# Hybrid-head diffusion layers: gate rows stored in runs of 32, a shorter wait ahead of the up-projection, and a table of ranks

## Chip, cores and metric

One Trainium2 chip, eight cores. Each core runs the same program on its own sample of the batch; there is no exchange between cores. The metric is the device time of the slowest core in microseconds (us). The engines of a core are TensorE (PE; PEld is its weight load), VectorE (DVE), ScalarE (ACT), GpSimd (POOL, or PoolE) and SyncE (SP); each works through its own list of instructions in order, and they meet at semaphores. SP and POOL also issue the DMAs.

## The reference

Two layers over 2048 latent tokens and 256 context tokens of width 1024 for each sample; the second layer does not update the context. In short:

```python
mod = silu(c) @ w_ada[l] + b_ada[l]            # six vectors: shift, scale, gate, twice
sh1, sc1, gt1, sh2, sc2, gt2 = split(mod, 6)   # modc likewise, from c_ctx, for the context
h = rms_norm(x, g_pre_mix) * (1 + sc1) + sh1
q, k, v, cv, cgt, sb, scg, su = split(h @ w_in)
a = latent_window_attention(rope(q), rope(k), v, kc, vc, sink)  # band of 128, context keys, a sink
cf = silu(layer_norm(dwconv31(cv * sigmoid(cgt)) + b))
s = sb * dwconv3(scg * su)
y = concat(rms_norm(a), rms_norm(cf), rms_norm(s)) @ w_out
x = x + gt1 * rms_norm(y, g_post_mix)
u = dwconv3(rms_norm(x) * (1 + sc2) + sh2) @ w_up)
x = x + gt2 * rms_norm((silu(u_gate) * u_val) @ w_down, g_post_ffn)
```

## The kernel before

**Tiles.** Tokens are 18 blocks of 128 (16 latent, 2 context) and, for the mixer, five tiles: T = 0 to 3 of 512 latent tokens, T = 4 the 256 context tokens, in layer 0 alone. So the mixer has five tiles in layer 0 and four in layer 1. The streams x and ctx lie in DRAM and pass through three buffers XT; normed blocks go to XN, are transposed on PE and lie, modulated, in HT (channels by tokens).

**Stages of a layer.** The w_ada blocks give the modulation MODC, of which `ab` (VectorE) makes scales and shifts AB and the gates GC. `proj` is the combined input projection, over eight blocks of w_in in two buffers WIN, for half of the tokens and then the other half. The mixer's chains are `scores`, `exps` and `values` (attention; its last step for head group c of tile T is `za`), `conf` and `conf_norm` (`conv` to `zc` 4 and 5), `short` (`zc` 6 and 7), `gnorm` (the group norms, ending in `zn`), and `tail`: the w_out pass `wo`, then `finish` (`post`: squares on ACT, the scale on POOL, and on VectorE the multiplication by that scale and by the gate row GB; then `residual` on POOL, `norm`, and `transposes` with the `ht` and `hd` copies). The feed-forward part goes over two halves of the tokens: `ffn_up` runs over 22 pairs of gate and value channels, each in three segments of some 384 tokens (six groups of eight matmuls a pair, on four PSUM banks), with three buffers for w_up; each group is followed by `taps` (one pass on ACT, two on VectorE), each pair by `gated` (silu on ACT, the product `gt` on POOL). `ffn_down` needs all of w_down, which comes in two loads `wdn` behind the last `wo` and behind `gt` of pairs 2 and 5.

**Memory.** One tile BIG holds nearly everything, in turns. The feed-forward buffers for w_up, taps and rows lie where w_in, keys, values, the short-convolution gates and part of the attention's buffers lay; w_down lies over w_out, the mixer's outputs Z and part of the queries; the products GT lie over the rest of the queries, the convolution inputs and their diagonal matrices. In layer 0 the buffers of the late w_ada blocks lie within w_out's place, so w_out's load waits for the last of these blocks. The w_ada blocks of layer 1 come during layer 0's mixer through the two WIN buffers, and the first w_up loads follow the last of them.

**Order.** `stage_order()` (lines 159 to 825) writes the order of all engines at once. Every stage is a chain that yields what its next step needs (engine, events, sometimes an extra delay) and then places it with an estimated time. `weave()` always takes the chain with the lowest sum of estimated start, rank and delay; `spawn(chain, rank)` sets the rank in us, lower going first. `TR = -0.1` serves the tail, `AR = 0.1` layer 1's w_ada blocks, and `short` has 0.2. The estimates only decide the order: on the chip each engine keeps its order and waits on semaphores.

**Gate rows.** The gates GC lie as 128 partitions by 32 columns (two gates, two streams, eight chunks of 128 channels). `gc_out` (L1616) stores them to a small array in DRAM, and `gates` (L1622) loads two rows of it, spread over all partitions, into GB, once for `post` of the mixer and once for that of the feed-forward part. SP waits for the store to land before GB's load, and issues tile loads and stores in the same order. In layer 0 `gc_out` comes when the last late w_ada block is through; in layer 1 it follows the transposes of the first token groups.

**From mixer to feed-forward.** Before `ffn_up` the program chain waits (in the planner) for the last tile's `pv` (the product with the values), `conv`, `za` 3, `zc` 7 and the group norms `zn` 3, 5 and 7; then comes `ffn_from` on POOL, which makes POOL wait for them before it writes GT; then `ffn_up`, with 0.3 us of delay on each step.

Lines named below: PE's matmuls are L980 and transposes L998, ACT's passes L1148, VectorE's L1296 to L1304, POOL's scale L1509 and residual L1574, the loads of w_ada L1528, w_in L1550, w_out L1563, w_up L1585, w_down L1590.

Of the kernel before, what the change touches and what calls it, by code (L numbers as in the profile page):

```python
# [153 lines left out]
TR = -0.1  # L154
AR = 0.1
# [6 lines left out]
def stage_order():  # L162
# [168 lines left out]
    def transposes(gid, group, us, which, banks, rank=0.0):  # L331
        for k in range(8):
# [3 lines left out]
            spawn(ht(gid, k, f, group, which), rank)  # L336
# [19 lines left out]
    def win_loads(l):  # L356
# [7 lines left out]
        if l + 1 < DEPTH:  # L364
            yield from ada_rest(l + 1, "win", 6, range(24), [], AR)

    def proj(l, half):
# [70 lines left out]
        for bi, (kind, idx, ch0) in enumerate(BLOCKS):  # L438
            if kind in ("qk", "kv"):
                for ci in range(2 if kind == "qk" else 1):  # L440
                    c = idx + ci
                    for g in groups:
# [4 lines left out]
                        else:  # L447
                            it = yield from job("pj", bi, g, c, ci, lambda n: ("rotm", n, 1))
                            spawn(rope(it))
# [61 lines left out]
    def conf(l, nT):  # L511
        yield "PE", [("roped", l, c, g) for c in range(5) for g in (0, 1)]
        for T in range(nT):
# [11 lines left out]
            spawn(conf_norm(l, T))  # L525
# [52 lines left out]
    def scores(l, nT):  # L578
        for T in range(nT):
            isctx, N, q0 = tgeom(T)  # L580
            packs = att_packs(T)
            for c in range(4):
                held = [None] * len(packs)
                spawn(values(l, T, c, packs, held))
                for ki, (entries, edges) in enumerate(packs):
# [8 lines left out]
                    spawn(exps(l, T, c, ki, bk, pt, w))  # L594
# [20 lines left out]
    def post(l, u, i, w, yb, final, y, t1, normed):  # L615
# [9 lines left out]
        for hf in range(2):  # L625
# [3 lines left out]
            spawn(residual(u, hf, t1[hf]), TR)  # L629
# [10 lines left out]
    def finish(l, u, i, w, yb, final, y, t1, t, gid):  # L640
        if gid is not None:
            spawn(norm(u, t, ("res", u, 1), gid), TR)
        yield from post(l, u, i, w, yb, final, y, t1, gid is not None)

    def tail(l, nT):
        yield "PE", [("proj", l, 1)]
        for T in range(nT):
# [6 lines left out]
            for t, i in enumerate(group):  # L654
# [8 lines left out]
                spawn(finish(l, u, i, 0, 2, False, y, (4, 5), t, gid), TR)  # L663
            spawn(transposes(gid, group, us, 1, (2, 3), TR), TR)

    def mixer(l):
        nT = 5 if l < DEPTH - 1 else 4
        spawn(scores(l, nT))
        spawn(conf(l, nT))
        spawn(short(l, nT), 0.2)  # L670
        spawn(tail(l, nT), TR)
# [22 lines left out]
    def ffn_up(l, half, banks):  # L694
        ta, tb, segs, width = ffn_geom(l, half)
        for p in range(NFF):
# [15 lines left out]
            spawn(gated(l, half, p, (p % 2) * 2, width, len(segs)))  # L712
# [11 lines left out]
    def gated(l, half, p, ub, width, ns):  # L724
        yield "ACT", [("tap2", l, half, p, 0, si) for si in range(ns)]
        step("silu", ("ACT", act(width), ("silu", l, half, p)), l=l, half=half, p=p, ub=ub, width=width, ns=ns)
        yield "POOL", [("silu", l, half, p)] + [("tap2", l, half, p, 1, si) for si in range(ns)] + ([("down", l, 0)] if half else [])
# [49 lines left out]
    def program():  # L777
        for l in range(DEPTH):
            nT = 5 if l < DEPTH - 1 else 4
            if l == 0:  # L780
# [7 lines left out]
                spawn(ada_rest(0, "late", 5, range(8, 24), [("tr", (0, "pre", 1), 7)], 0.0))  # L788
# [14 lines left out]
            u_last = [("zn", l, last, ch) for ch in (3, 5, 7)]  # L803
            yield "PE", [("pv", l, last, 3, len(att_packs(last)) - 1), ("conv", l, last, 1), ("za", l, last, 3), ("zc", l, last, 7)] + u_last
            step("ffn_from", ("POOL", 0.1, ("ffn_from", l)), l=l, nT=nT)
            spawn(wdn_loads(l))
            spawn(gates_after(l, nT))
            yield from behind(ffn_up(l, 0, (0, 1, 4, 5)), 0.3)
# [8 lines left out]
            if l + 1 < DEPTH:  # L817
                spawn(rope_load(l + 1))
                spawn(setup(l + 1), 3.0)

# [18 lines left out]
def emit(known):  # L839
# [20 lines left out]
    with st:  # L860
# [22 lines left out]
        GCS = [sb("GC%d" % i, [128, 32], F32) for i in range(2)]  # L883
        STAT = sb("STAT", [128, 64], F32)
# [87 lines left out]
        def pe_program(pe):  # L972
# [136 lines left out]
            def up(l, half, p, gv, seg, f, f_free, up, **_):  # L1109
                c0, n = seg[0:2]  # L1110
                free(f_free)
# [176 lines left out]
        def dve_program(dve):  # L1288
# [22 lines left out]
            def ab(l, part, key):  # L1311
# [7 lines left out]
                if part == 1:  # L1319
# [3 lines left out]
                    i.then_inc(*mark("gc", l))  # L1323

# [176 lines left out]
        def pool_program(pool):  # L1501
# [74 lines left out]
            def ffn_from(l, nT):  # L1576
                w.wait_ge(*after("za", l, nT - 1, 3))
                for ch in (3, 5, 7):
# [215 lines left out]
```

## Time and profile before

| | us |
|---|---|
| median of three runs | 2064.53 (2063.34 to 2066.08) |
| profiled execution | 2083.83 |
| its span, core 5, the slowest | 2082.3 |
| spans of the eight cores | 2059.3 to 2082.3 |
| PE busy | 1817.1 (87%) |
| DVE, ACT, POOL busy | 1108.3, 987.3, 617.8 |
| mean granted clock of TensorE, by core | 0.943 to 0.950 |

All rows are of core 5 unless another is named; times count from the start of its span. In a row of a timeline the bracket tells how long the engine had stood idle before the operation and what ended this; "issue" stands where it waited for nothing that the profile shows. SPq and POOLq are the DMA issues of these engines. A row of a window gives the stretch, its length, for each engine the busy time and the number of instructions, then the clock granted to TensorE as a share of full speed, the mean busy share of the DMA engines and the rate that they moved.

### The profile page before, as it was taken

The numbers are of one execution on the slowest core, as the hardware profiler recorded it, in microseconds if no ns is written. First come the engines' busy times: TensorE is split into PE (matmuls) and PEld (weight loads), VectorE is DVE, ScalarE is ACT, GpSimd is POOL, SyncE is SP. The second block draws the span as 40 slices with busy tenths as digits, with TensorE's granted clock in tenths as the row PEclk, the third lists the DMA queues.
The fourth block names the chain that finished last, engine by engine and source line by source line (L and its number), as shares of the span: only waits on it lengthen the run. The fifth ranks groups of instructions, "written<-read, shape, count | busy, mean of one in ns | idle before, by whom it ended". The sixth has DMA issues, their size and how long they took to land.

```text
span 2082.3 us, 34566 instructions; the slowest of 8 cores (2059.3 to 2082.3 us)
## 1 busy us (share of the span) xinstructions
PE 1817.1 (87%) x11290; PEld 922.1 (44%) x11290; DVE 1108.3 (53%) x2206; ACT 987.3 (47%) x1783; POOL 617.8 (30%) x598
## 2 busy tenths in 40 slices
PE   1598995898778999999999589988889799999997
PEld 1253442443434554455544244434434455445543
DVE  2214152565567883289942313456647688228841
ACT  2533453676554553355542322567775455125531
POOL 1113121333233333333323202112334233334332
PEclk9898997998889999999999789999989999999998
DMA  9657368535449533243423854032223943326521
GB/s 176 144 92 145 62 61 93 133 101 132 97 128 160 92 62 83 90 94 70 71 53 102 60 103 71 11 64 79 82 84 101 180 80 54 92 91 122 83 56 75
DMA packets 57070, 194.12 MB, mean 93 GB/s; under 512 B 14144, under 2 KB 14528, under 8 KB 54848
## 3 DMA queue, kind: packets, MB, share of 16 engines
q0 software_dynamic: 25056, 106.05, 32.7%
q1 hardware_dynamic: 31840, 85.87, 13.4%
q8 instruction: 95, 1.56, 0.3%
q14 instruction: 79, 0.65, 0.1%
HBM read 262.25 MB, written 35.68 MB: 143 GB/s over the span
## 4 chain that ended last, share of the span: by engine, by line
PE 66%; DMA 10%; DVE 7%; ACT 6%; issue 5%; another core or an unknown queue 3%; POOL 2%; DVEq 0%; POOLq 0%; ACTq 0%; SPq 0%
PE psf L980 65%; DVE BIG L1304 5%; DMA BIG<-wada 3%; DMA BIG<-wup 3%; ACT BIG L1148 3%; DMA BIG<-win 2%; ACT TMP L1148 1%; ACT HT L1148 1%; PE psf L998 1%; POOL STAT L1509 1%; DMA BIG<-wout 1%; DVE TMP L1304 1%; ACT XN L1148 1%; DMA XT<-x 0%
## 5 line engine op out<-in xcount | busy, mean ns | idle before, releaser
L980 PE MATMUL psf<-HT,BIG 128*128 128x386 bf16 (+5 forms) x4960 | 910.2, 345 | 60.7 <-DMA BIG<-win 24.5
L980 PE MATMUL psf<-BIG 128*128 128x512 bf16 (+9 forms) x3590 | 735.4, 371 | 75.9 <-ACT BIG L1148 29.6
L980 PEld LDWEIGHTS psf<-HT,BIG 128*128 128x128 bf16 x4960 | 487.4, 99 | 470.2 <-issue 95.4
L1304 DVE SCALAR_TENSOR_TENSOR BIG<-psf,VEC,BIG 128x448 f32<-128x448 f32 (+5 forms) x968 | 573.1, 625 | 98.5 <-ACT BIG L1148 69.8
L980 PEld LDWEIGHTS psf<-BIG 128*128 128x128 bf16 (+2 forms) x3590 | 303.4, 101 | 483.3 <-issue 207.9
L1148 ACT ACTIVATE BIG<-psf,VEC 128x384 f32<-128x384 f32 (+2 forms) x484 | 282.5, 587 | 280.7 <-PE psf L980 275.5
L1148 ACT ACTIVATE TMP<-psf 128x512 f32<-128x512 f32 (+1 forms) x156 | 92.0, 590 | 385.3 <-PE psf L980 382.8
L1148 ACT ACTIVATE BIG<-psf 128x512 bf16<-128x512 f32 (+2 forms) x362 | 197.9, 585 | 132.6 <-PE psf L980 131.6
L1598 POOL TENSOR_TENSOR BIG<-BIG 128x1152 bf16<-128x1152 bf16 (+1 forms) x88 | 197.0, 2239 | 165.6 <-DVE BIG L1304 165.6
L1509 POOL TENSOR_TENSOR STAT<-STAT,NHALF 128x1 f32<-128x1 f32 x138 | 88.4, 644 | 530.5 <-DVE STAT L1301 520.6
L1574 POOL TENSOR_TENSOR XT<-XT,TMP 128x512 f32<-128x512 f32 x136 | 176.7, 1318 | 67.1 <-DVE TMP L1304 67.0
L1296 DVE TENSOR_TENSOR STAT<-STAT 128x1 f32<-128x1 f32 x68 | 11.9, 175 | 265.2 <-ACT TMP L1148 265.2
L1148 ACT ACTIVATE BIG<-BIG 128x1152 bf16<-128x1152 bf16 (+3 forms) x124 | 120.1, 968 | 22.8 <-DVE BIG L1304 20.6
L1585 POOL DMA_DIRECT2D BIG<-wup x88 | 51.7, 588 | 253.5 <-PE psf L980 243.6
L1304 DVE SCALAR_TENSOR_TENSOR TMP<-psf,STAT,GB 128x512 f32<-128x512 f32 x136 | 95.8, 746 | 41.6 <-POOL STAT L1509 37.5
L1148 ACT ACTIVATE HT<-psf,AB 128x512 bf16<-128x512 bf16 (+1 forms) x116 | 82.4, 740 | 65.4 <-DVE AB L1317 32.7
L998 PE MATMUL psf<-IDENT,XN 128*128 128x128 bf16 x560 | 57.5, 237 | 40.7 <-ACT HT L1148 22.1
L1148 ACT ACTIVATE XN<-XT 128x1024 bf16<-128x1024 f32 x70 | 73.4, 1050 | 24.6 <-POOL XT L1574 7.3
L1550 POOL DMA_DIRECT2D BIG<-win x32 | 18.0, 564 | 194.4 <-PE psf L980 188.2
L1301 DVE TENSOR_SCALAR STAT<-STAT 128x1 f32<-128x1 f32 x138 | 20.9, 152 | 102.7 <-ACT XN L1148 95.6
L980 PE MATMUL psf<-BIG,ONESB 128*64 128x512 bf16 (+3 forms) x496 | 74.1, 322 | 0.0
L980 PE MATMUL psf<-CCB,BIG 128*128 128x2 bf16 x768 | 25.8, 164 | 52.1 <-DMA BIG<-wada 45.3
(78 smaller groups left out, 1012.9 us busy)
## 6 DMA issues: line engine op xcount, KB each, us to landing
BIG<-wup POOLq DMA_DIRECT2D x88, 512.0 KB, 5.7
xs_scratch<-XT SPq DMA_DIRECT2D x52, 512.0 KB, 2.6
XT<-xs_scratch SPq DMA_DIRECT2D x51, 512.0 KB, 3.7
BIG<-wada POOLq DMA_DIRECT2D x40, 512.0 KB, 7.5
XT<-x SPq DMA_DIRECT2D x32, 512.0 KB, 5.9
BIG<-win POOLq DMA_DIRECT2D x32, 512.0 KB, 6.3
BIG<-wdn POOLq DMA_DIRECT2D x4, 2816.0 KB, 25.9
out<-XT SPq DMA_DIRECT2D x16, 512.0 KB, 2.6
```

The costliest lines, as they stand in the source:

```text
L980: return pe.matmul(out, lhsT, rhs, start=start, stop=stop, skip_group_check=True)
L998: i = pe.transpose(psb[f][:, t * 128:(t + 1) * 128], XN[:, t, k * 128:(k + 1) * 128], IDENT[:])
L1148: return act.activation(out=out, in_=in_, func=func, **kw)
L1296: return dve.tensor_tensor(out=out, in0=in0, in1=in1, op=op)
L1301: return dve.tensor_scalar(out=out, in0=in0, scalar1=s1, scalar2=s2, op0=op0, op1=op1)
L1304: return dve.scalar_tensor_tensor(out=out, in0=in0, scalar=s, in1=in1, op0=op0, op1=op1)
L1509: return pool.tensor_tensor(out=out, in0=in_, in1=NHALF[:, 0:1], op=ALU.pow)
L1550: pool.dma_start(out=WIN[buf][:, :, :], in_=wv).then_inc(*landed("win%d" % buf, l, half, bi))
L1574: pool.tensor_tensor(out=x, in0=x, in1=TMP[t1][:, :], op=ALU.add).then_inc(*mark("res", u, hf))
L1585: pool.dma_start(out=WUP[p % 3][:, :, :], in_=wuv).then_inc(*landed("wup%d" % (p % 3), l, half, p))
L1598: pool.tensor_tensor(out=GT[:, p, 0:width], in0=CROW[ub][:, 0:width], in1=CROW[ub + 1][:, 0:width], op=ALU.mult).then_inc(*mark("gt", l, h ...
```

## The change

Three things. **Gate rows:** VectorE transposes GC by blocks of 32 by 32 into a new tile GCT behind `ab` (in layer 1 after layer 0's store has landed), and SP stores GCT in four DMAs of 32 rows with 32 consecutive floats each, instead of one DMA with single floats. **Up:** the program chain waits ahead of `ffn_up` for `pv`, `za` 3 and `zc` 7 of the last tile only; the matmuls of pair 0 of the first half wait for `za` 3 and `zc` 7 on PE. `ffn_from` becomes a chain of its own on POOL, behind `conv`, `za` 3 and `zc` 4 to 7, and each `gt` is placed behind it. **Ranks:** a table RANK takes the place of TR, AR and of ranks written at the calls, with other values.

```diff
-TR = -0.1
-AR = 0.1
+RANK = {"ht": -0.08, "rope": 0.06, "conf norm": 0.1, "values": 0.0, "exps": 0.0, "residual": 0.8, "norm": -0.12, "finish": -0.1,
+        "tail ht": -0.11, "transposes": 0.0, "scores": 0.0, "conf": -0.01, "short": 0.24, "tail": -0.11, "late": -0.52,
+        "next": 0.1, "up": 0.56, "gated": 0.05}
...
-            spawn(ht(gid, k, f, group, which), rank)
+            spawn(ht(gid, k, f, group, which), rank + RANK["ht"])
...
-            yield from ada_rest(l + 1, "win", 6, range(24), [], AR)
+            yield from ada_rest(l + 1, "win", 6, range(24), [], RANK["next"])
...
-                            spawn(rope(it))
+                            spawn(rope(it), RANK["rope"])
...
-            spawn(conf_norm(l, T))
+            spawn(conf_norm(l, T), RANK["conf norm"])
...
-                spawn(values(l, T, c, packs, held))
+                spawn(values(l, T, c, packs, held), RANK["values"])
...
-                    spawn(exps(l, T, c, ki, bk, pt, w))
+                    spawn(exps(l, T, c, ki, bk, pt, w), RANK["exps"])
...
-            spawn(residual(u, hf, t1[hf]), TR)
+            spawn(residual(u, hf, t1[hf]), RANK["residual"])
...
-            spawn(norm(u, t, ("res", u, 1), gid), TR)
+            spawn(norm(u, t, ("res", u, 1), gid), RANK["norm"])
...
-                spawn(finish(l, u, i, 0, 2, False, y, (4, 5), t, gid), TR)
-            spawn(transposes(gid, group, us, 1, (2, 3), TR), TR)
+                spawn(finish(l, u, i, 0, 2, False, y, (4, 5), t, gid), RANK["finish"])
+            spawn(transposes(gid, group, us, 1, (2, 3), RANK["tail ht"]), RANK["transposes"])
-        spawn(scores(l, nT))
-        spawn(conf(l, nT))
-        spawn(short(l, nT), 0.2)
-        spawn(tail(l, nT), TR)
+        spawn(scores(l, nT), RANK["scores"])
+        spawn(conf(l, nT), RANK["conf"])
+        spawn(short(l, nT), RANK["short"])
+        spawn(tail(l, nT), RANK["tail"])
...
-            spawn(gated(l, half, p, (p % 2) * 2, width, len(segs)))
+            spawn(gated(l, half, p, (p % 2) * 2, width, len(segs)), RANK["gated"])
...
-        yield "POOL", [("silu", l, half, p)] + [("tap2", l, half, p, 1, si) for si in range(ns)] + ([("down", l, 0)] if half else [])
+        yield "POOL", [("silu", l, half, p), ("ffn_from", l)] + [("tap2", l, half, p, 1, si) for si in range(ns)] + ([("down", l, 0)] if half else [])
...
-                spawn(ada_rest(0, "late", 5, range(8, 24), [("tr", (0, "pre", 1), 7)], 0.0))
+                spawn(ada_rest(0, "late", 5, range(8, 24), [("tr", (0, "pre", 1), 7)], RANK["late"]))
...
-            u_last = [("zn", l, last, ch) for ch in (3, 5, 7)]
-            yield "PE", [("pv", l, last, 3, len(att_packs(last)) - 1), ("conv", l, last, 1), ("za", l, last, 3), ("zc", l, last, 7)] + u_last
-            step("ffn_from", ("POOL", 0.1, ("ffn_from", l)), l=l, nT=nT)
+            spawn(ffn_from(l, nT))
+            yield "PE", [("pv", l, last, 3, len(att_packs(last)) - 1), ("za", l, last, 3), ("zc", l, last, 7)]
-            yield from behind(ffn_up(l, 0, (0, 1, 4, 5)), 0.3)
+            yield from behind(ffn_up(l, 0, (0, 1, 4, 5)), RANK["up"])
...
+    def ffn_from(l, nT):
+        yield "POOL", [("conv", l, nT - 1, 1), ("za", l, nT - 1, 3)] + [("zc", l, nT - 1, ch) for ch in (4, 5, 6, 7)]
+        step("ffn_from", ("POOL", 0.1, ("ffn_from", l)), l=l, nT=nT)
...
+        GCT = sb("GCT", [128, 32], F32)
...
+                if p == 0 and half == 0:
+                    w.wait_ge(*after("za", l, last_T[l], 3))
+                    w.wait_ge(*after("zc", l, last_T[l], 7))
...
+                    w.wait_ge(*after("gc", l))
+                    if l > 0:
+                        w.wait_ge(*after("gates", l - 1))
+                    dve.transpose(GCT[:], GCS[l % 2][:]).then_inc(*mark("gct", l))
...
-                for ch in (3, 5, 7):
-                    w.wait_ge(*after("zn", l, nT - 1, ch))
+                for ch in (4, 5, 6, 7):
+                    w.wait_ge(*after("zc", l, nT - 1, ch))
...
-                w.wait_ge(*after("gc", l))
-                sp.dma_start(out=d_g[l].rearrange("a (k p) -> p a k", p=128),
-                             in_=GCS[l % 2][:].rearrange("p (a k) -> p a k", k=8),
-                             allow_slow_non_contiguous=True).then_inc(*landed("gates", l))
+                w.wait_ge(*after("gct", l))
+                rows = d_g[l].rearrange("a (k j r) -> j (a k) r", j=4, r=32)
+                for j in range(4):
+                    sp.dma_start(out=rows[j], in_=GCT[32 * j:32 * j + 32, :]).then_inc(*landed("gates", l))
```

## Rows read from the trace of the kernel before

**Rows 1.** The page: busy time of the engines; the chain that ended last, by engine.

```profile
PE 1817.1 (87%) x11290; PEld 922.1 (44%) x11290; DVE 1108.3 (53%) x2206; ACT 987.3 (47%) x1783; POOL 617.8 (30%) x598
...
PE 66%; DMA 10%; DVE 7%; ACT 6%; issue 5%; another core or an unknown queue 3%; POOL 2%; DVEq 0%; POOLq 0%; ACTq 0%; SPq 0%
```

**Rows 2.** Windows: stretch, length; busy PE, PEld, DVE, ACT, POOL; PEclk, DMA share, GB/s.

```profile
325.00:350.00 25.00, 14.42 (x105) 6.29 (x105) 3.53 (x8) 6.47 (x13) 1.08 (x2) 0.65 0.77 116
...
575.00:600.00 25.00, 12.69 (x57) 5.95 (x56) 13.97 (x33) 12.39 (x25) 5.80 (x8) 0.67 0.32 111
...
700.00:725.00 25.00, 25.00 (x153) 14.76 (x152) 21.42 (x39) 13.96 (x23) 10.32 (x7) 1.00 0.45 75
...
1200.00:1225.00 25.00, 20.75 (x74) 8.29 (x75) 1.39 (x2) 3.80 (x7) 1.05 (x2) 0.77 0.79 158
...
1550.00:1575.00 25.00, 17.87 (x104) 7.85 (x105) 8.36 (x16) 11.41 (x21) 2.98 (x4) 0.66 0.28 74
```

**Rows 3.** DMA issues of the whole run: count, size of each, median us to landing.

```profile
gates<-GC SPq DMA_DIRECT2D x2, 16.0 KB, 48.1
...
GB<-gates SPq DMA_DIRECT2D x4, 1024.0 KB, 7.8
...
xs_scratch<-XT SPq DMA_DIRECT2D x52, 512.0 KB, 2.6
...
BIG<-wup POOLq DMA_DIRECT2D x88, 512.0 KB, 5.7
```

**Rows 4.** Timeline, layer 0, core 5: start, us, engine, operation [idle before].

```profile
295.83 0.38 SPq L1618 DMA_DIRECT2D gates<-GC  x1
...
308.08 0.58 POOL L1563 DMA_DIRECT2D BIG<-wout  x1 [0.61 <-POOL BIG L1554]
...
329.01 0.43 PE L980 MATMUL psf<-BIG 128*64 128x256 bf16 x2 [14.14 <-issue]
...
343.24 2.29 PE L980 MATMUL psf<-BIG 128*128 128x512 bf16 x5 [5.23 <-DMA BIG<-wout]
...
354.43 1.41 DVE L1304 SCALAR_TENSOR_TENSOR TMP<-psf,STAT,GB 128x512 f32<-128x512 f32 x2 [3.33 <-DMA GB<-gates]
```

**Rows 5.** Timeline of core 0, the same place.

```profile
340.72 4.85 PE L980 MATMUL psf<-BIG 128*128 128x512 bf16 x11 [23.20 <-DMA BIG<-wout]
```

**Rows 6.** Timeline, start of layer 1, core 5.

```profile
1163.70 0.38 SPq L1618 DMA_DIRECT2D gates<-GC  x1
...
1200.09 16.86 PE L980 MATMUL psf<-HT,BIG 128*128 128x512 bf16 x64 [20.31 <-DMA BIG<-win]
...
1221.11 4.42 PE L980 MATMUL psf<-HT,BIG 128*128 128x512 bf16 x10 [4.17 <-DMA BIG<-win]
```

**Rows 7.** DMA of two stretches: 1206 to 1225 in all; layer 1's w_out.

```profile
DMA packets 864, 3.67 MB, mean 193 GB/s; under 512 B 96, under 2 KB 96, under 8 KB 736
...
BIG<-wout POOLq DMA_DIRECT2D x1, 2048.0 KB, 15.7
```

**Rows 8.** Timeline, end of layer 0's mixer.

```profile
561.95 0.42 DVE L1296 TENSOR_TENSOR BIG<-psf,BIG 128x256 bf16<-128x256 f32 x1 [0.61 <-ACT BIG L1148]
...
563.22 1.13 POOL L1585 DMA_DIRECT2D BIG<-wup  x2
...
595.97 2.67 PE L980 MATMUL psf<-HT,BIG 128*128 128x385 bf16 x8
```

**Rows 9.** Timeline, end of layer 1's mixer.

```profile
1568.67 6.53 PE L980 MATMUL psf<-BIG 128*128 128x512 bf16 x16 [3.45 <-DVE BIG L1304]
```

**Rows 10.** Timeline, up-projection of both layers.

```profile
663.15 5.16 PE L980 MATMUL psf<-HT,BIG 128*128 128x385 bf16 x20 [7.65 <-DMA BIG<-wup]
...
1645.91 4.30 PE L980 MATMUL psf<-HT,BIG 128*128 128x385 bf16 x14 [10.44 <-DMA BIG<-wup]
```

**Rows 11.** Windows, the two mixers between these places.

```profile
362.00:563.00 201.00, 173.84 (x1464) 84.48 (x1460) 114.34 (x225) 132.26 (x265) 61.15 (x67) 0.91 0.47 114
...
1225.00:1560.00 335.00, 302.78 (x2052) 138.56 (x2050) 171.90 (x279) 200.79 (x388) 85.01 (x82) 0.97 0.26 64
```

## The prediction

> **What bounds the kernel now.** I read the page first: TensorE (PE) is busy for 87% of core 5's span, and the chain that ended last, which lies on PE for 66% and on DMA for 10% [rows 1]. So the question is where PE stands still. The 25-us windows answer it: in the steady part of the up-projection PE is busy 25.00 of 25 us, but four other places are thin: 14.42 us near 325, 12.69 near 575, 20.75 near 1200 and 17.87 near 1550, each at a granted clock of 0.65 to 0.77 [rows 2]. Then I read, in the timeline, what ended the idle time in each.
>
> The first place is layer 0's mixer. SyncE starts the store of the gates at 295.83. After it PE stands 14.14 us with no wait that the profile shows ("issue"), then 5.23 us for w_out, whose load was started at 308.08; then VectorE waits 3.33 us for the gate rows GB with the first `post` [rows 4]. The store is 16 KB and takes 48.1 us (median of two), while stores of 512 KB take 2.6 us [rows 3]. Core 0 has no "issue" gap but waits 23.20 us for w_out instead [rows 5]: it is one loss, which shows at two places.
>
> The second place is the start of layer 1. The same store starts at 1163.70; behind it PE waits 20.31 us for a block of w_in, until 1200.09, and 4.17 us for a later block [rows 6]. The third and fourth are the ends of the two mixers: in layer 0 the last attention tile leaves VectorE at 561.95, and the first up group starts only at 595.97 [rows 8]; in layer 1 PE waits 3.45 us for the last group norm [rows 9].
>
> **Part 1: the gate rows.** Removed: a store of 2 x 2048 runs of one float. Added: on VectorE one wait and one 32-by-32 block transpose of 128x32; on SyncE four stores of 32 runs of 128 B each. The transpose has no row; two `post` passes over 128x512, sixteen times its size, take 1.41 us [rows 4], so it costs 0 to 0.7 us, once a layer, and I take 0.4. It stands behind `ab` on VectorE, while PE has conv and scores queued: nothing on the path. SyncE issues four times 0.3 us instead of once; behind it stand GB's load and, in layer 1, tile loads. The store: 48.1 us over 4096 runs is 11.7 ns a run, so 128 runs cost 1.5 us beside a fixed 2.6 (the 512-KB store): 4 us; if the four stores went one after the other, 10.4. Either is far from late: GB needs 4 + 7.8 us from 295.8 [rows 3], thus 308, or 314, and the first `post` stands at 354.43, some 332 in the new order.
>
> Layer 0 gets back 14.14 + 5.23 us of PE waiting. The next late thing is w_out itself: its load started at 308.08, and layer 1's, with nothing beside it, took 15.7 us [rows 7], so 323.8; PE would come to it at 343.24 - 19.4 = 323.9. New wait 0 to 3 us. GB's 3.33 lies on VectorE, where the row's scale may come in a little later than VectorE fell idle: 0 to 3.3, I take 2.5, near the row. Clock: 14.42 busy us at 0.65 would be 9.4 at full clock, at most 5.0; I take 4, since the tail chain runs there as well. Together **26** (17, if w_out is late by 3 and the clock and GB give little; 28).
>
> Layer 1 gets back 20.31 + 4.17 = 24.5, and of the clock (20.75 us at 0.77, at most 4.8) 3. But what was spread now meets: the rope table (1 MB), a tile ahead (0.5), GB (1), two tiles (1) and the block of w_in (0.5), 4 MB from 1163.6 on. After the store was through, this kernel moved 193 GB/s [rows 7]: 4 MB take 21 us, until 1184.5, and PE needs the block at 1200.09 - 20.31 = 1179.8. If PoolE's queue (table, then w_in: 1.5 MB) gets half of that rate, the block is there after 3.0 MB, at 1179. So a new wait of 0 to 4.7, I take 2.5, halfway; the block behind it 1 more. Together **24** (16 to 29: the low end if both blocks come 4 later and the clock gives nothing). The Trainium skill, "DMA: Bandwidth & Descriptors", section "Queues, rings and completion order", says that each DMA engine takes turns between its queues packet by packet: by that the block comes at 1179, not at 1184.5, and the sum would be 2.5 us better.
>
> **Part 2: up waits for attention.** Removed: `ffn_up` no longer follows the last tile's group norms (zn) and conv; PE waits in the first group for za 3 and zc 7 alone. Added: `ffn_from` is a chain of PoolE, which waits for conv, za and zc 4 to 7, and every `gt` comes behind it. Layer 0: attention is through at 562, but the w_up loads are issued only at 563.22 (they follow the last w_ada block) and land 5.7 us later [rows 3], so up starts near 570 instead of 595.97 [rows 8]. From 575 to 600 PE idles 12.31 us, VectorE 11.03 [rows 2]. One up group costs PE 25.00/153 x 8 = 1.31 us and VectorE 21.42/153 x 8 = 1.12: VectorE has room for 9.8 groups, 12.9 us of PE. The clock (12.69 at 0.67) adds at most 4.2. Of these 16.5 I take **11**, since the taps share VectorE and ScalarE with the context tile's chain. Queued behind a blocked `ffn_from` on PoolE are the rstd and residual steps of the last tiles and later w_up loads; `gt` of pair 0 is needed only when pair 2 writes its row, two pairs of six groups after the start (12 x 1.31 = 16 us), so zc has that long. Layer 1: its w_up blocks lie ready, 7.13 us of PE are idle between 1550 and 1575, and 17.87 busy us at 0.66 hold at most 6.1 of slow clock [rows 2]; the 3.45 of rows 9 are the piece that goes for certain. I take **7** (2 to 13). What is late next is w_up behind the two loads of w_down: PE waits 7.65 and 10.44 us there [rows 10]. Up arriving earlier does not shrink these; closer w_down issues could add 5 each, more distance could take 5. I take zero.
>
> **Part 3: ranks.** They change the order in which the planner places steps, nothing else: `residual` from -0.1 to 0.8, `late` 0 to -0.52, `up` 0.3 to 0.56, the others by at most 0.1. The trace cannot show the new order. Its reach: in the two mixers, between the places above, PE idles 201 - 173.84 = 27.2 and 335 - 302.78 = 32.2 us [rows 11], in pieces, over nine tiles. One fifth either way is 12 us; all shifts but one are smaller than one `post` pass of 0.7 us, and nothing says which way they fall: **0, from -12 to +12**.
>
> **Sum.** 26 + 24 + 11 + 7 = 68 us of 2083.83, the profiled execution: 2015.8. The median of the runs is 2064.53, a factor of 0.9907: **1997 us**.
>
> **Rivals.**
> A: the tails give nothing: up groups sit in PE's order ahead of the last tiles' steps, or w_down's blocks come closer and PE waits in the up stage instead. For: 10.44 us are lost there already. Against: VectorE has 11 us free. 18 us less: 2015.
> B: in the "issue" gap PE stands for a reason of its own, and the gap stays wherever the store goes. Against: it ends at 329, within the store's 48.1 us, and core 0 loses the same time on w_out. 14 us less: 2011. The Trainium skill, "Runtime: NRT & Kernel Launch", section "Instruction fetch mechanics", calls the cost of going on to the next block of instructions mostly hidden; by that the gap would not be a fetch held up by the store, and this rival would hold. The 14.14 us beside the store speak against it.
> C: the change doesn't do what it says: runs of 128 B still hold the queues half as long. Half of 50 us is lost: 2022. Against: the cost goes with the runs, and there are 32 times fewer.
> D: the ranks pay: a fifth of 59.4 us: 1985.
> E, the other side: the ranks cost. The planner places each engine's steps by estimated times and the engines keep that order; if residuals placed later hold XT and the transposes, each tile of the mixer stalls PE once more. Nine tiles idle 6.6 us each now; from 7.6 us more each, more than twice that, the 68 are gone: 2064 and above. Shifts under 0.9 us speak against it.
>
> **How the numbers follow.** Forecast 0.68, A 0.10, B 0.05, C 0.04, D 0.08, E 0.05. The range takes A to D and the bounds of the parts (the unknowns add up to some 19 us when they fall independently): 1978 to 2024. A measurement of this kernel tells 0.2% from no change, so within that lies only a narrow part of E: faster 0.95, same 0.02, slower 0.03.
>
> **What would show it.** Right: the gates' store lands within 10 us; no "issue" gap after it, w_out waited for under 4 us; at layer 1's start a wait for w_in of under 7 us; the first up group near 570 minus the 26 us; the clock at 0.9 or more in the four windows. Wrong: a long landing again (C), the gap without the store (B), longer w_up waits than 7.65 and 10.44 (A), mixers with clearly more or less idle than 59 us (E, D).

## The result, and the profile after

| | before | after | forecast |
|---|---|---|---|
| runs, us | 2064 (median; 2059.9 to 2066.1) | 1984.6 and 1987.3 | 1997 (1978 to 2024) |
| ratio of the runs | 1 | 0.9624 [0.9597, 0.9652] | 0.967 |
| profiled execution, us | 2083.83 | 1987.34 | |

The ratio is worth 77.6 us of 2064; the two profiled executions lie 96.5 us apart, because that of before was 20 us above its median. Differences of stages against before are therefore some 20 us too large in sum; those among the kernels after it are not. Two more executions of the kernel after took 2212.2 and 2253.5 us, with a granted clock of 0.81 to 0.85 on cores 0 to 3 against 0.96 to 0.97 on the others; such executions are left out of all ratios and medians here.

The page of the kernel after: span, busy engines, DMA packets, the chain that ended last.

```profile
span 1985.8 us, 34587 instructions; the slowest of 8 cores (1964.2 to 1985.8 us)
...
PE 1792.3 (90%) x11290; PEld 919.0 (46%) x11290; DVE 1116.1 (56%) x2208; ACT 985.1 (50%) x1785; POOL 613.0 (31%) x598
...
DMA packets 49231, 194.14 MB, mean 98 GB/s; under 512 B 6304, under 2 KB 6688, under 8 KB 47008
...
PE 75%; DMA 9%; ACT 5%; issue 5%; DVE 4%; POOL 1%; POOLq 0%; DVEq 0%; ACTq 0%; SPq 0%
```

PE has 9 points more of the chain [rows 1]. Its DMA issues, which answer to [rows 3] and the last of [rows 7]:

```profile
BIG<-wup POOLq DMA_DIRECT2D x88, 512.0 KB, 5.9
BIG<-wdn POOLq DMA_DIRECT2D x4, 2816.0 KB, 25.9
GB<-gates SPq DMA_DIRECT2D x4, 1024.0 KB, 6.8
BIG<-wout POOLq DMA_DIRECT2D x2, 2048.0 KB, 14.9
gates<-GCT SPq DMA_DIRECT2D x8, 4.0 KB, 4.0
```

One of the four pieces of a gates store now lands in 4.0 us (median); on core 1 GB's load goes out 5.4 us behind the first piece in layer 0 and 9.6 us in layer 1, where core 5 of the kernel before took 53.9 and 42.6 us for the same. Windows of core 1 at the places of [rows 2]: the mixer's first tails, the end of layer 0's mixer, the start of layer 1, the end of its mixer.

```profile
300.00:325.00 25.00, 21.63 (x203) 10.02 (x203) 14.66 (x26) 19.16 (x40) 3.35 (x5) 0.93 0.73 134
...
500.00:525.00 25.00, 18.38 (x126) 9.24 (x126) 16.27 (x45) 13.95 (x33) 7.27 (x10) 0.86 0.51 89
...
1125.00:1150.00 25.00, 22.51 (x113) 10.39 (x111) 11.73 (x59) 6.50 (x11) 1.58 (x3) 1.00 0.64 144
...
1450.00:1475.00 25.00, 20.93 (x134) 10.34 (x130) 13.14 (x26) 19.23 (x38) 8.12 (x8) 0.73 0.41 125
```

The two holes of part 1 are filled, at a clock of 0.93 and 1.00. The two just ahead of the first up groups have shrunk (18.38 busy us for 12.69, 20.93 for 17.87), but the clock there is still 0.86 and 0.73. The timeline of core 1 shows two things that the forecast does not have [rows 4, 6, 8, 10]:

```profile
177.69 1.72 SPq L1632 DMA_DIRECT2D gates<-GCT  x4
183.13 0.34 SPq L1639 DMA_DIRECT2D GB<-gates  x1
...
303.52 0.57 POOL L1575 DMA_DIRECT2D BIG<-wout  x1 [0.55 <-POOL BIG L1566]
...
325.26 1.41 DVE L1312 SCALAR_TENSOR_TENSOR TMP<-psf,STAT,GB 128x512 f32<-128x512 f32 x2 [0.81 <-POOL STAT L1521]
...
512.75 1.11 POOL L1597 DMA_DIRECT2D BIG<-wup  x2
...
519.64 5.43 PE L985 MATMUL psf<-HT,BIG 128*128 128x385 bf16 x32 [1.60 <-DMA BIG<-wup]
...
566.80 0.62 POOL L1602 DMA_DIRECT2D BIG<-wdn  x1 [0.55 <-PE psf L985]
...
595.47 0.59 POOL L1602 DMA_DIRECT2D BIG<-wdn  x1
596.08 26.69 PE L985 MATMUL psf<-HT,BIG 128*128 128x385 bf16 x144 [5.47 <-DMA BIG<-wup]
...
632.09 28.08 PE L985 MATMUL psf<-HT,BIG 128*128 128x385 bf16 x158 [9.33 <-DMA BIG<-wup]
...
1134.83 15.51 PE L985 MATMUL psf<-HT,BIG 128*128 128x512 bf16 x74 [2.07 <-DMA BIG<-win]
...
1552.97 47.23 PE L985 MATMUL psf<-HT,BIG 128*128 128x385 bf16 x272 [9.04 <-DMA BIG<-wup]
```

First, the gates leave at 177.69, not at 296: the ranks let the late w_ada blocks through early. Second, the up groups start at 519.64 and then wait for w_up behind the two loads of w_down, 5.47 and 9.33 us, where there was one wait of 7.65 [rows 10].

### The profile page after: what moved, and what is told of

Same layout as the page of the kernel before. It is cut to its first block, busy times and chain, and to the rows that moved or that the text cites. A ratio compares the mean times of both kernels' runs of the same rounds, so it can differ in the third digit from the quotient of the medians.

```text
span 1985.8 us, 34587 instructions; the slowest of 8 cores (1964.2 to 1985.8 us)
## 1 busy us (share of the span) xinstructions
PE 1792.3 (90%) x11290; PEld 919.0 (46%) x11290; DVE 1116.1 (56%) x2208; ACT 985.1 (50%) x1785; POOL 613.0 (31%) x598
## 4 chain that ended last, share of the span: by engine, by line
PE 75%; DMA 9%; ACT 5%; issue 5%; DVE 4%; POOL 1%; POOLq 0%; DVEq 0%; ACTq 0%; SPq 0%
PE psf L985 74%; DMA BIG<-wup 4%; DMA BIG<-wada 4%; ACT BIG L1156 3%; DVE BIG L1312 2%; ACT HT L1156 2%; DMA BIG<-win 1%; PE psf L1003 1%; ACT TMP L1156 1%; POOL STAT L1521 1%; DVE XN L1308 0%; DVE TMP L1312 0%; DVE BIG L1304 0%; POOL BIG L1610 0%; DVE TMP L1304 0%
## 5 line engine op out<-in xcount | busy, mean ns | idle before, releaser
L985 PE MATMUL psf<-HT,BIG 128*128 128x386 bf16 (+5 forms) x4960 | 914.1, 345 | 37.5 <-DMA BIG<-wup 25.4
L985 PE MATMUL psf<-BIG 128*128 128x512 bf16 (+7 forms) x3590 | 711.9, 364 | 51.1 <-ACT BIG L1156 26.4
L985 PEld LDWEIGHTS psf<-HT,BIG 128*128 128x128 bf16 x4960 | 487.3, 99 | 444.6 <-issue 71.1
L1312 DVE SCALAR_TENSOR_TENSOR BIG<-psf,VEC,BIG 128x448 f32<-128x448 f32 (+5 forms) x968 | 582.9, 626 | 98.5 <-ACT BIG L1156 62.3
L985 PEld LDWEIGHTS psf<-BIG 128*128 128x128 bf16 (+2 forms) x3590 | 301.2, 99 | 439.0 <-issue 140.7
L985 PE MATMUL psf<-BIG,ONESB 128*64 128x512 bf16 (+3 forms) x496 | 72.5, 317 | 0.0
L1308 DVE TENSOR_SCALAR XN<-XT,STAT 128x1024 bf16<-128x1024 f32 x70 | 57.4, 822 | 23.9 <-POOL STAT L1521 23.3
L985 PE MATMUL psf<-CCB,BIG 128*128 128x2 bf16 x768 | 25.8, 164 | 47.9 <-DMA BIG<-wada 47.2
```

Source lines behind the costliest of these rows:

```text
L985: return pe.matmul(out, lhsT, rhs, start=start, stop=stop, skip_group_check=True)
L1308: return dve.tensor_scalar(out=out, in0=in0, scalar1=s1, scalar2=None, op0=op0)
L1312: return dve.scalar_tensor_tensor(out=out, in0=in0, scalar=s, in1=in1, op0=op0, op1=op1)
```

## The experiments

All kernels in one table. The ratio is to the kernel before on the same chip. The next columns are medians over eight cores of the profiled execution: from the start to the first `post` of layer 0's feed-forward part, and from layer 1's first projection to the first `post` of its feed-forward part (the rest hardly moves: 354 to 358 between, 290 behind, 287 with w_down in pieces). The last two are PE's waits for w_up, mean of the cores, from the first `post` of the mixer to the first `post` of the feed-forward part.

| kernel | parts | ratio [95%] | layer 0, us | layer 1, us | w_up L0 | w_up L1 |
|---|---|---|---|---|---|---|
| before | | 1 | 798.8 | 629.1 | 7.3 | 10.2 |
| e1_rows | 1 | 0.9751 [0.9732, 0.9770] | 770.9 | 597.1 | 6.9 | 8.4 |
| e2_up | 2 | 1.0040 [1.0023, 1.0056] | 796.7 | 625.8 | 16.6 | 9.7 |
| e3_ranks | 3 | 0.9796 [0.9779, 0.9813] | 767.0 | 606.4 | 7.1 | 10.0 |
| e4_noranks | 1, 2 | 0.9798 [0.9776, 0.9819] | 774.1 | 598.5 | 15.1 | 8.2 |
| after | 1, 2, 3 | 0.9624 [0.9597, 0.9652] | 747.8 | 583.2 | 14.9 | 9.1 |
| e8_no_up | 1, 3 | 0.9657 [0.9638, 0.9676] | 754.4 | 585.7 | 6.3 | 8.8 |
| e10_wdn | 1, 2, 3, w_down in 11 | 0.9442 [0.9424, 0.9461] | 729.4 | 573.1 | 0.7 | 0.0 |
| e11_no_up_wdn | 1, 3, w_down in 11 | 0.9548 [0.9491, 0.9606] | 745.4 | 571.3 | 0.0 | 0.0 |
| e9_residual | after, residual -0.1 | 0.9600 [0.9578, 0.9621] | 743.9 | 585.0 | 13.5 | 8.8 |
| e5_late0 | after, late 0.0 | 0.9718 [0.9696, 0.9741] | 766.2 | 582.5 | 6.0 | 8.6 |
| e7_onlylate | 1, 2, late -0.52 | 0.9896 [0.9817, 0.9975] | 780.5 | 600.6 | 11.6 | 9.1 |
| e12_conf0 | after, conf 0.0 | 0.9787 [0.9760, 0.9815] | 759.0 | 608.3 | 6.4 | 13.6 |
| e13_mixer | after, four ranks back | 0.9856 [0.9835, 0.9877] | 781.3 | 597.7 | 14.0 | 9.0 |

### Each part alone

**e1_rows**, part 1 on the kernel before:

```diff
+                    dve.transpose(GCT[:], GCS[l % 2][:]).then_inc(*mark("gct", l))
...
-                sp.dma_start(out=d_g[l].rearrange("a (k p) -> p a k", p=128),
...
+                for j in range(4):
+                    sp.dma_start(out=rows[j], in_=GCT[32 * j:32 * j + 32, :]).then_inc(*landed("gates", l))
```

> The kernel before with part 1 alone (VectorE transposes the gate columns, four stores of 32 runs of 128 B take the place of one store of 4096 single floats); wait for the up group and ranks as before. Theory by parts (the sum of the prediction): 26 us in layer 0 and 24 at the start of layer 1, scaled by 0.9907: 49.5 us less than the kernel before, near 2014; the layer-0 store still issued near 296, landing in 4 us; no gap without a cause on PE behind it, w_out waited for under 3 us; w_in under 7 us at layer 1's start. Rival (the clogged queues hid a second loss, so that rows alone bring more, because the tail chains, the clock and the tiles ahead gain too): 60 us less or more, near 2004. Rival (another load is late instead): 30 us less or fewer, near 2034.

Measured 51.4 us less (0.9751). Timeline of core 6, then PE's waits from 285 to 345 (line waited for: us in total, times, longest; lines are numbered in each kernel by itself, so PE's matmuls are L980 before and L981, L984 or L985 in the others):

```profile
290.73 2.21 SPq L1625 DMA_DIRECT2D gates<-GCT  x4
295.76 0.34 SPq L1632 DMA_DIRECT2D GB<-gates  x1
```

```profile
PE psf L981 <- ACT BIG L1149: 3.4, 4, 1.6
PE psf L981 <- DMA BIG<-wout: 2.3, 1, 2.3
```

The store leaves at the old place, SP issues GB's load 5 us later, and PE waits 2.3 us for w_out (at most 3.1 on any core); no gap without a cause is left (0.6 us at most, 14.14 before). At layer 1's start w_in is waited for 1.0 to 4.0 us. Rival B falls: the gap went with the long store. The planner gives every engine the same order of steps as before, so the gain comes of the store and not of another order.

**e2_up**, part 2 on the kernel before:

```diff
-            yield "PE", [("pv", l, last, 3, len(att_packs(last)) - 1), ("conv", l, last, 1), ("za", l, last, 3), ("zc", l, last, 7)] + u_last
+            yield "PE", [("pv", l, last, 3, len(att_packs(last)) - 1), ("za", l, last, 3), ("zc", l, last, 7)]
```

> The kernel before with part 2 alone (the first up group waits for za 3 and zc 7 alone, a PoolE chain of its own frees the gated rows); store and ranks as before. Theory by parts: 11 us in layer 0's tail and 7 in layer 1's, 18 us less, near 2046; first up group near 570 on a core where it was 596. Rival A (the up stage gives it back, since the w_down loads come closer and PE waits longer for w_up): tails shorter by 15 us or more together, but the waits for w_up longer by as much, time within 6 us of the kernel before. Rival (the tails give more than was put, as conv and the norms of the context tile then run beside the up-projection): 25 us less or more, near 2038.

Measured 0.4% slower, 8 us, where 18 us less were forecast. The first up group came at 555 (median) instead of 587, but PE's wait for w_up in layer 0 rose from 7.3 to 16.6 us: nearest to rival A, whose bound of 6 us it exceeds.

**e3_ranks**, the table alone:

```diff
-TR = -0.1
-AR = 0.1
+RANK = {"ht": -0.08, "rope": 0.06, "conf norm": 0.1, "values": 0.0, "exps": 0.0, "residual": 0.8, "norm": -0.12, "finish": -0.1, 
+        "tail ht": -0.11, "transposes": 0.0, "scores": 0.0, "conf": -0.01, "short": 0.24, "tail": -0.11, "late": -0.52, 
...
```

> The kernel before with part 3 alone (the table of ranks); the store of single floats and the wait of the first up group as before. Theory by parts: the ranks order steps and bring nothing, 2064 within 12 us. Rival D (the ranks pay): 15 to 30 us less, for the rank of the late w_ada blocks moves layer 0's gates store from 296 to about 175, away from w_out's load, so that the 14 us gap and the 5 us wait behind it shrink even with the old store, and residuals placed later free the mixers. Rival (moved ahead, the 48 us store meets the w_in loads and costs as much there): no change, with a wait for w_in or w_ada near 175 to 225 in place of the gap near 315.

Measured 42 us less, more than even the rival had. Timeline of core 7 (SP), then PE's waits, 178 to 230 and 1110 to 1160:

```profile
173.02 0.38 SPq L1619 DMA_DIRECT2D gates<-GC  x1
192.10 0.33 SPq L1628 DMA_DIRECT2D GB<-gates  x1
```

```profile
PE psf L981 <- DMA BIG<-win: 15.5, 1, 15.5
...
PE psf L981 <- DMA BIG<-win: 10.9, 1, 10.9
```

The old store now leaves at 173 and holds back a block of w_in there (15.5 us on this core, 7.9 us for w_ada on core 5; 3 to 16 us for both over the cores). With the short store at the same place, in the kernel after, no core waits for w_in there, and none over 2.6 us at once for w_ada. It is not free, but w_out and the "issue" gap behind 296, which cost 17 to 25 us on each core, are rid of it, so a piece of part 1's gain is taken here too.

**e4_noranks**, the changed kernel with all the old ranks:

```diff
-            yield from behind(ffn_up(l, 0, (0, 1, 4, 5)), RANK["up"])
+            yield from behind(ffn_up(l, 0, (0, 1, 4, 5)), 0.3)
...
-                spawn(ada_rest(0, "late", 5, range(8, 24), [("tr", (0, "pre", 1), 7)], RANK["late"]))
+                spawn(ada_rest(0, "late", 5, range(8, 24), [("tr", (0, "pre", 1), 7)], 0.0))
```

> The changed kernel with the old ranks (parts 1 and 2 without part 3). Theory by parts: as the changed kernel or some 11 us slower, 1986 to 1997, if the ranks bring nothing and the forecast of the two parts was 0 to 11 us low. Rival D (the ranks pay): 2005 or more, 20 us and more above the changed kernel; layer 0 and the mixers are then the stages in which it is slower.

0.9798: part 2 costs 9.7 us on top of rows alone (0.9751), and the ranks give 36 us on top of parts 1 and 2. PE's waits behind the first up group of layer 0, first e1_rows (core 6), then e4_noranks (core 6):

```profile
PE psf L981 <- DMA BIG<-wup: 7.2, 1, 7.2
```

```profile
PE psf L984 <- DMA BIG<-wup: 17.5, 3, 13.1
PE psf L984 <- DVE TMPB L1303: 3.5, 1, 3.5
```

### Where part 2 went

**e8_no_up**, the changed kernel with the old wait ahead of `ffn_up` and the old `ffn_from`:

```diff
-            yield "PE", [("pv", l, last, 3, len(att_packs(last)) - 1), ("za", l, last, 3), ("zc", l, last, 7)]
+            u_last = [("zn", l, last, ch) for ch in (3, 5, 7)]
+            yield "PE", [("pv", l, last, 3, len(att_packs(last)) - 1), ("conv", l, last, 1), ("za", l, last, 3), ("zc", l, last, 7)] + u_last
```

> Parts 1 and 3 without part 2: the changed kernel with the old wait of the first up group (behind the last tile's conv and norms). Theory after the first four runs (part 2 costs: alone it made the kernel 0.4% slower, and rows with part 2 took 0.5% longer than rows alone): 0.951 to 0.956 of the kernel before, 12 to 24 us faster than the changed kernel, with one wait for w_up of 6 us in layer 0 instead of two of 14.5 together. Rival (with the new ranks part 2 pays, since up groups at rank 0.56 stand behind the steps of the last tiles): 0.968 or more, 12 us or more slower than the changed kernel, lost between the last attention tile and the first ffn_down.

Neither: 0.9657. With the new ranks part 2 is worth 7 us, hardly clear of the noise (its interval and that of the kernel after overlap by 0.0014); with the old ones it costs 10. In layer 0 it takes PE's wait for TMP from VectorE from 16.3 to 5.4 us and the wait for w_up from 6.3 to 14.9 (means of the cores). This kernel has the order of steps of e3_ranks with the short store, so part 1 is worth 29 us behind the new ranks (0.9796 to 0.9657) where it was worth 51 alone.

**e10_wdn**, the changed kernel with w_down in pieces:

```diff
-        for h in range(2):
-            yield "POOL", [("wo", l, nT - 1), ("pv", l, nT - 1, 3, len(att_packs(nT - 1)) - 1), ("gt", l, 0, 2 + 3 * h)]
+        for h in range(11):
+            yield "POOL", [("wo", l, nT - 1), ("pv", l, nT - 1, 3, len(att_packs(nT - 1)) - 1), ("gt", l, 0, 2 + h)]
...
-                pool.dma_start(out=WDN[:, 11 * h:11 * h + 11, :], in_=wdv[:, 11 * h:11 * h + 11, :]).then_inc(*landed("wdn%d" % h, l))
+                pool.dma_start(out=WDN[:, 2 * h:2 * h + 2, :], in_=wdv[:, 2 * h:2 * h + 2, :]).then_inc(*landed("wdn", l))
```

> The changed kernel with w_down in 11 loads of 512 KB, one behind each gated pair from the third on, in place of two of 2816 KB behind the third and the sixth. Theory (a block of w_up that is queued behind 2816 KB of w_down lands late, and PE waits for it; 14.5 us in layer 0 and some 10 in layer 1): these waits fall to 3 us or less in both layers, 15 to 22 us faster than the changed kernel, 0.951 to 0.955 of the kernel before. Rival (it is the sum of bytes in this stretch, wherever they are queued): waits for w_up of 8 us or more in smaller pieces, within 6 us of the changed kernel. Rival (the last pieces come too late for ffn_down): a new wait of PE for w_down.

0.9442, 1951 us: 35 us faster than the changed kernel, the fastest version here. DMA issues from 500 to 800, first of e10_wdn, then of the kernel after:

```profile
BIG<-wup POOLq DMA_DIRECT2D x25, 512.0 KB, 6.5
BIG<-wdn POOLq DMA_DIRECT2D x11, 512.0 KB, 6.6
```

```profile
BIG<-wup POOLq DMA_DIRECT2D x25, 512.0 KB, 6.7
BIG<-wdn POOLq DMA_DIRECT2D x2, 2816.0 KB, 28.9
```

The medians of w_up hide what counts, its blocks between 560 and 620, again e10_wdn (core 6), then the kernel after (core 1):

```profile
DMA to landing us min/median/max: 5.1/9.3/13.9
```

```profile
DMA to landing us min/median/max: 16.8/21.6/24.5
```

PE's waits behind the first up group of layer 0, e10_wdn (core 6), then the kernel after (core 1):

```profile
PE psf L985 <- DMA BIG<-wup: 1.9, 1, 1.9
```

```profile
PE psf L985 <- DMA BIG<-wup: 16.4, 3, 9.3
```

The same bytes by the same queue, but no w_up block stands behind 28.9 us of w_down: the waits fall by 14.2 and 9.1 us. PE's order of steps is the same in both kernels, so the gain is not one of another order. The edit cuts w_down's loads and spreads them over eleven pairs at once; cutting alone was not run. PE is also busy 5.5 us less (1786.8 against 1792.3), at a granted clock of 0.968 against 0.963 on the slowest cores. The rest was not traced.

**e11_no_up_wdn**, the edits of e8_no_up and of e10_wdn together:

> Parts 1 and 3 without part 2, with w_down in 11 loads. Theory (w_down's two long loads took back what part 2 gave, so part 2 is worth its full size once they are split): slower than the changed kernel with 11 loads by 11 to 18 us, 0.9495 to 0.953 of the kernel before; PE then waits some 16 us for TMP from VectorE at the end of layer 0's mixer instead of 5. Rival (part 2 is worth as little as with the long loads): 0.947 or less, within 6 us.

1967.4 us (median), 16 above e10_wdn. Layer 0 is 16.0 us longer, and PE's wait for TMP from VectorE stands at 16.7 us instead of 5.0 (means of the cores). So with w_down out of the way part 2 gives layer 0 what the forecast had (11, at most 16.5); layer 1 gains nothing from it (571.3 against 573.1): PE's waits in the 45 us ahead of its first up group fall from 11.4 to 6.9 us, but those from there to the first `post` rise from 1.7 to 6.2 (means of the cores).

### What the ranks do

`weave()` compares start + rank, and the start is

```python
        t = now[engine]
        for want in wants:
            k = known(want)
            if k is None:
                return None
            t = max(t, k)
```

so all chains of one engine whose wants are met have the same start, the engine's own time, and a difference of 0.01 decides between them as surely as one of 1. Against a chain whose wants are met only later the rank still counts as a distance in us. Of RANK's lines the diffs below show the entries that change.

**e9_residual**:

```diff
-"residual": 0.8
+"residual": -0.1
```

> The changed kernel with one rank of the table put back: residual from 0.8 to -0.1. Theory (the one large shift carries what the ranks give in the mixers, 21 us in layer 0 and 8 in layer 1 against the changed kernel with all old ranks): 15 to 30 us slower than the changed kernel, 0.970 to 0.977 of the kernel before. Rival (the gain is of many small shifts or of the late w_ada blocks): within 6 us of the changed kernel, 0.960 to 0.966.

No difference (0.9600, intervals overlap). The largest shift of the table changes few places: of the 1492 steps that the planner gives PE, 50 stand at another place.

**e12_conf0**:

```diff
-"conf": -0.01
+"conf": 0.0
```

> The changed kernel with one rank of the table changed by a hundredth: conf from -0.01 to 0.0. It rewrites most of PE's order all the same (the residual's rank, changed by 0.9, rewrote little). Theory (the size of a shift says nothing on what it moves; a rank is a draw among many orders): over 6 us away from the changed kernel, to the slower side, 0.966 to 0.980 of the kernel before, with the difference in the two mixers. Rival (orders that differ by so small a shift are of one quality): 0.959 to 0.966.

34 us slower from one hundredth; 752 of PE's 1492 steps stand at another place. Layer 0 is 11 us longer and layer 1 25, of which 24 lie ahead of its first mixer `post`, so the theory had the size and missed the place. PE's waits in layer 1 (core 1), first e12_conf0, then the kernel after:

```profile
PE psf L985 <- DVE TMP L1304: 10.1, 6, 5.8
PE psf L985 <- DVE TMP L1312: 6.0, 6, 2.4
```

```profile
PE psf L985 <- DVE TMP L1304: 3.3, 4, 1.1
```

**e5_late0**:

```diff
-"late": -0.52
+"late": 0.0
```

> The changed kernel with one rank of the table put back: late (the w_ada blocks of layer 0 behind the first 8) from -0.52 to 0.0. The gates store then comes late again, near 290, but it is short now. Theory (the early blocks matter for the old store alone): 0 to 7 us slower than the changed kernel, 0.962 to 0.966 of the kernel before, all of it ahead of the first post of layer 0. Rival (the early blocks are what the ranks give): 15 us or more slower, 0.970 or more.

The rival held: 19 us slower, all of it in layer 0 (9 of it ahead of the first `post`); the gates leave at 264 to 269, not near 290. The early w_ada blocks matter beyond the store: with them the first w_up load is issued at 511.7 (median), without them at 547.6, and the first up group follows it, 517.7 or 561.5.

**e7_onlylate**, e4_noranks with one rank of the table:

```diff
-                spawn(ada_rest(0, "late", 5, range(8, 24), [("tr", (0, "pre", 1), 7)], 0.0))
+                spawn(ada_rest(0, "late", 5, range(8, 24), [("tr", (0, "pre", 1), 7)], -0.52))
```

> Parts 1 and 2 with the old ranks, but late at -0.52 (one rank of the table alone). Theory (the gain of the ranks has two parts that add up: the early w_ada blocks, 19 us by the run that put late back, and the rest): 0.968 to 0.973 of the kernel before, the first w_up load near 512 and the first up group near 518. Rival (late brings something only with the other ranks): 0.977 or more. Rival (late brings nearly all): 0.965 or less.

2036 us, against 2026 for e4_noranks (medians): the first rival held, on the old ranks the same shift gives nothing and rather costs. The first w_up load comes 8 us earlier (519.4, median), but the mixer's first `post` 21 us later (347.6 against 326.1) and the first up group 9 us later (543.9). The interval is wide, since one run took 2057. What single ranks give doesn't add up.

**e13_mixer**, four ranks of the changed kernel put back:

```diff
-"conf": -0.01, "conf norm": 0.1, "short": 0.24, "transposes": 0.0
+"conf": 0.0, "conf norm": 0.0, "short": 0.2, "transposes": -0.1
```

> The changed kernel with four ranks put back: conf, conf norm, short and transposes (the chains of conv, short mixing and tail transposes in the mixers); late, up, rope and ht stay new. Theory (these carry what late does not, some 19 us: 12 in layer 0's mixer and some 16 in layer 1): 10 to 20 us slower than the changed kernel, 0.967 to 0.973 of the kernel before, with PE's wait for BIG from VectorE in layer 1's mixer back from 3 to 10 us. Rival (rope and ht carry it, in the projections): within 6 us of the changed kernel.

0.9856, slower than with all ranks old (0.9798): a mixture of two tables is worse than either. PE's wait for BIG from VectorE in layer 1 stayed at 3.2 us, so that is not what these four carry. Layer 1 stands at 597.7, against 598.5 with all ranks old and 583.2 with all new: in this table its 15 us hang on these four, as the theory had it, and by e12_conf0 on conf alone; layer 0 lost 34 us where 12 were expected.

## Why the prediction was right, and where it was not

The time was 11 us lower than forecast and within the range; the parts don't bear that out one by one. In the order 1, 2, 3 they measured -51.4, +9.7 and -36 us, against -49.5, -18 and 0 in the forecast (scaled by 0.9907). Two errors cancelled, of 28 us in part 2 and 36 in part 3, so that the total came this near is luck. The worth of a part also depends on the others: alone the three measured -51, +8 and -42.

**Part 1 held.** Sum 49.5, measured 51.4. Its terms: the store, 4 taken and 10.4 as the bound, took 4.0 us for one of its pieces and 5.4 and 9.6 us in all; PE's busy time fell by 3.7 and 4.7 us in the two layers from before to e1_rows (means of the cores), where the clock was put at 4 and 3; w_out waited for 0 to 3.1 us (0 to 3); no "issue" gap; layer 1's w_in 1.0 to 4.0 us, mean 2.1, where 2.5 + 1 was taken. By the turns of the Trainium skill, "DMA: Bandwidth & Descriptors", section "Queues, rings and completion order", the first of these two would have been nothing, so 1 in all; 2.1 lies between (1.5 for the first block, 0.5 for the second). The section "Instruction fetch mechanics" of "Runtime: NRT & Kernel Launch", also the Trainium skill, calls the cost of going on to the next block of instructions mostly hidden. If the 14.14 us were such a fetch, the measurement goes against the page, and decides: with the short store at the same place (e1_rows) they are gone. What PE lacked there no run shows. The kernel before has a hint: DMA of core 5 from 315 to 329, by queue (packets, MB, share of the time of 16 engines):

```profile
q0 software_dynamic: 26, 0.34, 70.2%
q1 hardware_dynamic: 1655, 0.01, 37.2%
q8 instruction: 1, 0.02, 3.2%
```

Beside 1655 packets of SyncE's queue, 0.01 MB in all, 26 packets of POOL's loads took 70% of the engines' time and moved 0.34 MB. The one packet of 16 KB of instructions took 7.2 us (3.2% of 16 times 14), where the median of all 95 on this core is 0.94, and it ended 1.4 us before PE went on. Core 1, with a gap of 2.7 us, has one of 3.2 us beside it; on core 3, with a gap of 5.0, the nearest took 1.4. So PE may have stood for its own instructions, held up by the store; that is likely and not shown.

**Part 2 failed at two terms.** The first: "Up arriving earlier does not shrink these; closer w_down issues could add 5 each, more distance could take 5. I take zero." The waits for w_up grew in layer 0 by 8 (6.9 to 15.1 from e1_rows to e4_noranks), since the w_down loads follow `gt` 2 and 5 and so move ahead with the up groups. With the new ranks the 11 us of layer 0's tail are there once those waits are gone (16.0 from e11_no_up_wdn to e10_wdn, near the top of the bounds, 16.5); under the old ranks w_down in pieces was not run. There, from e1_rows to e4_noranks, PE's waits in the 45 us ahead of the first up group fall from 20.4 to 8.8 us and those behind it rise from 10.9 to 28.9, of which w_up is 8 and most of the rest waits for VectorE. The second term is layer 1's 7, with "the 3.45 of rows 9 are the piece that goes for certain": that idle time moved behind the first up groups and did not go, as e11_no_up_wdn and e10_wdn show. Rival A, in both of its halves, was the right mechanism, at a chance of 0.10.

**Part 3 failed at its reasoning:** "all shifts but one are smaller than one `post` pass of 0.7 us, and nothing says which way they fall: 0, from -12 to +12". Between ready chains only the sign of a difference counts, as the code of `weave()` has it and e12_conf0 and e9_residual bear out, so the sizes bound nothing. The ranks measured 36 us on top of parts 1 and 2, and of four tables that differ from this one in one to four ranks three lie 19 to 48 us above it. PE's idle time from e4_noranks to the kernel after fell from 57.0 to 43.2 us in layer 0 (from the mixer's first `post` on) and from 39.3 to 30.0 in layer 1: BIG from VectorE 10.6 to 3.3 in layer 1; TMP from ScalarE 3.7 to 0 and TMPB from VectorE 3.5 to 0 in layer 0. Why this order has fewer of these waits than the old one was not worked out. Rival D named the cause at a third of its size, 12 us of 36; that its time, 1985, was measured too is luck, since part 2 took back what D lacked.

**Signs.** Store, gap, w_out and w_in came as put; the clock reached 0.9 in two of the four windows; the first up group came at 519.64 instead of 544, since its w_up load, behind the last w_ada block, was issued earlier; longer w_up waits, put down as a sign of A, were there in layer 0 alone (7.3 to 14.9; layer 1 10.2 to 9.1), and mixers with less idle time, a sign of D, in both layers.

## What to carry to other kernels

When work is moved ahead, list what is triggered by that work (here w_down's loads behind `gt`) and what shares their queue: a load of 28.9 us ahead of the blocks that the next 10 us need is worth cutting into pieces of their size and spreading, and doing so gave more (35 us) than moving the work (7, and 16 once this was done). In a greedy planner like this one a rank decides between ready steps by its sign alone, so its effect is found by trying orders and not read from its size; here single entries moved the time by 0 to 34 us, so expect tens of us either way. Test the parts alone even where the sum fits.

## What the runs showed that was not expected

The store of 4096 single floats took, until GB's load was issued, 20 to 54 us by core at 289 to 296 in the kernel before and 19 to 28 us at 169 to 196 in e3_ranks. Its cost to PE depends on what stands behind it: 17 to 25 us at the first place, 3 to 16 at the second. The clock ahead of the first up group of layer 1 stayed at 0.73 in the mean while PE was busy 20.93 of 25 us: it lay at the lower level (0.50, 1.2 GHz) from 1460 to 1470, behind 5 us in which PE was busy for 2.30. And w_down's 5.6 MB, which cost PE 15 and 9 us as two loads, cost it 0.7 and 0.0 as eleven.
